# A decoder step on one core: searches spread over more slots, the mixer's second part alone between them, and nine gather buffers divided 5 and 4 instead of 4 and 5

## The chip, the cores and the metric

The kernel runs on 1 core of one Trainium2 chip. Its time is in device microseconds (us), from the start to the end of one execution. TensorE (PE) multiplies, VectorE (DVE) and ScalarE (ACT) compute, GpSimd (POOL) issues the gathers, SyncE (SP) issues the plain transfers, and 16 DMA engines move the data.

## The reference, cut to what matters

One decoder layer: a mixer (two recurrent branches, gated and merged, with an output projection) and then PEER, a retrieval of single-neuron experts. PEER makes the work that this change is about:

```python
def one(xb):                                      # per block of tokens
    q = (xb @ wq).reshape(TOKEN_BLOCK, 8, 2, 128)
    s = einsum('thcd,ckd->thck', q, subkeys)       # scores against 2 x 128 keys, 8 heads
    sv, si = lax.top_k(s, 16)
    cand = sv[:, :, 0, :, None] + sv[:, :, 1, None, :]
    cidx = si[:, :, 0, :, None] * 128 + si[:, :, 1, None, :]
    top_v, top_pos = lax.top_k(cand.reshape(.., 256), 16)
    eidx = take_along_axis(cidx, top_pos)          # 8 x 16 experts per token
    g = softmax(top_v)
    a = gelu(einsum('td,thkd->thk', xb, u_tab[eidx]))
    return einsum('thk,thkd->td', g * a, v_tab[eidx])
```

There are 1024 prompt tokens, 8 tiles of 128, and 8 sample tokens, which are tile 8. Each token needs 128 rows of `u_tab` and 128 rows of `v_tab`, of 4 KB each, so a tile of the prompt needs 128 gathers of 512 KB from each table.

## The kernel before, in words

The program has three parts. The first normalises, and the second runs the mixer for chunks 0 to 3 of the prompt and for the sample. The third, `merged`, does everything else at once: the mixer's second part (chunks 4 to 7 for 4 heads, 16 steps `m`), the output projection, norm and expert search of tiles 0 to 8, the gathers, and the sums over the gathered rows.

A *U row* is one gather of 128 experts, one for each token of a tile. VectorE multiplies it with the tile's normalised input and sums along it (L2478). A *V row* is one gather of the 128 experts of one token; TensorE multiplies it with a column of weights into the accumulators (L2112). V rows are multiplied in pairs: both halves of the pair's 1024 columns are done together, and only then are both buffers given back (`v_used`). There are `RU` U buffers and `RV` V buffers, used in turn; GpSimd issues all gathers in one order (L1932) and waits before each for its buffer.

All engines follow one list, `merged_schedule`. It is made of *slots*, 128 for each of 9 periods. In period -1 slot o holds only a U row of tile 0 (row o + 21, since 21 rows are gathered during the search of tile 0; none from slot 107 on). In period i, slot o holds V row o of tile i and U row o + 4 of tile i + 1, and slot number 128 (i + 1) + o. The last slot of a period also holds what turns the scores of a tile into weights (gelu, weigh, a transpose on TensorE at L2026, fills).

The other work, the background, is laid between the slots: a list of items gets a span of slots, and each item is put at the slot that answers to its share of the list's summed `COST`. A tile costs 122.0 of these units and the whole second part of the mixer 1252.8. Before the change, tile 1 has slots 0 to 119; then one list with tiles 2 and 3, the mixer and tile 4 has slots 128 to 503, so that the mixer stands from V row 56 of tile 0 to V row 90 of tile 2; tiles 5 to 8 have one period each.

A search handles the heads in a pipeline. Head t goes through `q` (query product on TensorE, copied by ScalarE), `qT` (transpose), `sc` (scores, TensorE, into one bank that VectorE must have read for the head before), `best`, `sums` and `pick` (VectorE). A tile begins with `tile_in` (SyncE loads the residual input and the mixed tile), `out` (output projection in four quarters), `norm2` and `x2_out`; `search_in` loads weights and parameters, for tile 0 and again for tile 4, since the mixer's weights lie in the same place in between.

Of the kernel before, what the change touches and what calls it, by code (L numbers as in the profile page):

```python
# [20 lines left out]
CHUNKS = T // P  # L21
# [1312 lines left out]

C1 = CHUNKS - C0
STEPS = HEADS * C1
RU = 4
RV = 5
V_LAG = 4
TILES = CHUNKS + 1  # L1340
RING = 5
# [10 lines left out]
def place(m):  # L1352
# [4 lines left out]
COST = {"out": 3.6, "norm2": 4.5, "hT": 2.4, "q": 3.6, "qT": 0.8, "sc": 0.8, "best": 2.4, "sums": 2.2, "pick": 2.6,  # L1357
        "softmax": 1.0, "idxT": 0.5, "p": 3.6, "gate": 2.0, "pre": 2.5, "t1": 1.5, "powers": 1.2, "conv": 1.0,
        "kq": 1.8, "tap": 1.2, "ev": 0.7, "y": 1.2, "ey": 0.7, "qk": 3.0, "s2": 3.0, "s2e": 1.2, "att": 1.5, "s3": 3.2,
        "num": 1.3, "squares2": 1.0, "cst": 1.3, "mix": 4.5, "s4": 0.8, "mT": 0.5}  # L1360


def begin_items(n):

    order = [("search_in", n, 0)] if n in (0, C0) else []
    return order + [("tile_in", n, 0)] + [("out", n, k) for k in range(4)] + [("norm2", n, 0), ("x2_out", n, 0)]


def search_items(n, after_head, ending):

    order = [("hT", n, 0)]
    for t in range(PH + 3):
        if t < PH:
            order += [("q", n, t)]
        else:
            third = len(ending) * (t - PH) // 3
            order += ending[third:len(ending) * (t - PH + 1) // 3]
        if t >= 3:
            order += [("best", n, t - 3)]
        if 1 <= t < PH + 1:  # L1380
            order += [("qT", n, t - 1)]
        if t >= 3:
            order += [("sums", n, t - 3)]
        if 2 <= t < PH + 2:
            order += [("sc", n, t - 2)]
        if t >= 3:
            order += [("pick", n, t - 3)] + after_head(t - 3)
    order += [("softmax", n, 0)]
    if n < CHUNKS:
        order += [("idxT", n, 0)]  # L1390
    return order
# [6 lines left out]
def mixer_items():  # L1398

    order = [("mixer_in", 0, 0)] + [("chunk_in", x, 0) for x in range(2)] + [("gain_in", 0, 0)]  # L1400
    order += [("w_in", 0, g) for g in range(NG)] + [("gates_in", x, 0) for x in range(2)] + [("state_in", 0, 0)]
    for g in range(NG):
        order += [("p", 0, 2 * g), ("p", 0, 2 * g + 1), ("ev", 0, g)]
        if g in (2, 3):
            order += [("gate", 0, g)]
    order += [("chunk_in", 2, 0)]
    for m in range(STEPS):
        x = m + 1

        def project(g):  # L1410
            if x == STEPS:
                return []
            more = [("w_in", x // C1 + 1, g)] if x % C1 == C1 - 1 and x + 1 < STEPS else []
            if g == NG - 1 and x + 2 < STEPS:
                more += [("chunk_in", x + 2, 0)]
            return [("p", x, 2 * g), ("p", x, 2 * g + 1)] + more

        def ahead(*items):
            return list(items) if x < STEPS else []

        last = m % C1 == C1 - 1
# [12 lines left out]
        if last:
            order += [("state_out", m // C1, 0)]
            if m + 1 < STEPS:
                order += [("state_in", m // C1 + 1, 0)]
        order += ahead(("gate", x, 3))
        if x < STEPS and x % C1 == C1 - 1 and x + 1 < STEPS:
            order += [("gain_in", x // C1 + 1, 0)]  # L1440
    return order


def rows_items():

    slots = []
    for i in range(-1, CHUNKS):
# [1 line left out]
        if i >= 0:  # L1449
            extra[36], extra[68] = [("fill", i, 2)], [("fill", i, 3)]  # L1450
        if 0 <= i < C0 - 2:
            extra[10] = [("h2_in", i + 2, 0)]
        if i == CHUNKS - 1:
            extra[2] = [("spread", CHUNKS, 0)]
            extra[38] = [("start", CHUNKS, 0)]
# [27 lines left out]
    return slots  # L1483


SOON = 1
EARLY = 3 * (PH - 1)


def merged_schedule():  # L1490
# [4 lines left out]
    def with_rows_in(items, n):  # L1495
        at = items.index(("x2_out", n, 0)) + 1
        return items[:at] + [("h2_in", n, 0)] + items[at:]
# [4 lines left out]
    def chain(tiles):  # L1502
        items = begin_items(tiles[0]) if tiles else []
        for n in tiles:
            items += search_items(n, lambda hd: [], begin_items(n + 1) if n + 1 in tiles else [])
        return items

    spans = [(with_rows_in(chain(range(1, SOON + 1)), 1), 0, SLOTS - 8),
             (chain(range(SOON + 1, C0)) + mixer_items() + with_rows_in(prepare_items(C0), C0), SLOTS, C0 * SLOTS - 8)]
    for n in range(C0 + 1, TILES):  # L1510
        items = prepare_items(n)
        lo = (n - 1) * SLOTS
        spans.append((with_rows_in(items, n) if n < CHUNKS else items, lo, lo + SLOTS - 10))
    work = [[] for _ in slots]
    for items, lo, hi in spans:
        cost = [COST.get(what, 0.0) for what, n, k in items]
# [3 lines left out]
            done_cost += c  # L1520
    for background, slot in zip(work, slots):
        order += background + slot
    return order


# [1082 lines left out]
```

How the kernel before makes its waits and increments, by code:

```python
    def __call__(self, ins):  # L56
        self.count += 1
        ins.then_inc(self.sem, 1)
        self.eng.wait_ge(self.sem, self.base + self.count)
        if self.mark is not None:
            self.eng.sem_inc(self.mark, 1)
# [136 lines left out]
        @block.gpsimd  # L198
        def _(pool):
            ident, mask = res["ident"], res["upper"]
            nc.gpsimd.memset(ident[:], 0.0).then_inc(ident_done, 1)
            nc.gpsimd.memset(rows[:], 0.0).then_inc(consts_done, 1)
            nc.gpsimd.memset(ones[:], 1.0).then_inc(consts_done, 1)
            nc.gpsimd.memset(mrun[:], 0.0).then_inc(consts_done, 1)
            nc.gpsimd.memset(res["eye8"][:], 0.0).then_inc(ident_done, 1)
            pool.wait_ge(ident_done, 2)
            pool.wait_ge(consts_done, 2)
            nc.gpsimd.affine_select(out=ident[:], in_=ident[:], compare_op=ALU.not_equal, fill=1.0,
                                    base=0, pattern=[[-1, P]], channel_multiplier=1).then_inc(ident_done, 1)
# [2 lines left out]
                                    base=0, pattern=[[1, P]], channel_multiplier=-1).then_inc(ident_done, 1)  # L212
            nc.gpsimd.affine_select(out=res["eye8"][:], in_=res["eye8"][:], compare_op=ALU.not_equal, fill=1.0,
                                    base=0, pattern=[[-1, NS], [1, NS]], channel_multiplier=0).then_inc(ident_done, 1)
            pool.wait_ge(hc_done, done(1))
            for g in range(NG):
                load_group(pool, io, res, g, 0)
# [1126 lines left out]
def after(eng, sem, count):  # L1346
    if count > 0:
        eng.wait_ge(sem, count)
```

## Time and profile before

| | |
|---|---|
| median of 3 runs | 4861.5 us (4853.7 to 4863.4) |
| the profiled execution | 4865.5 us, span 4863.6 us |
| TensorE busy | 3550.3 us, 73% of the span |
| VectorE busy | 2815.5 us, 58% |
| GpSimd busy | 2294.6 us, 47% |
| ScalarE busy | 618.0 us, 13% |
| gathers | 1129.45 MB of 1285.70 MB moved |

The shares are means over stretches with different limits, so the table only says that no engine is full over the whole span. The span is the time from the first to the last instruction of the program in the profile; the execution's own time is 1.9 us longer.

### The profile page before, as it was taken

The numbers are of one execution on the slowest core, as the hardware profiler recorded it, in microseconds if no ns is written. First come the engines' busy times: TensorE is split into PE (matmuls) and PEld (weight loads), VectorE is DVE, ScalarE is ACT, GpSimd is POOL, SyncE is SP. The second block draws the span as 40 slices with busy tenths as digits, with TensorE's granted clock in tenths as the row PEclk, the third lists the DMA queues.
The fourth block names the chain that finished last, engine by engine and source line by source line (L and its number), as shares of the span: only waits on it lengthen the run. The fifth ranks groups of instructions, "written<-read, shape, count | busy, mean of one in ns | idle before, by whom it ended". The sixth has DMA issues, their size and how long they took to land.

```text
span 4863.6 us, 37778 instructions
## 1 busy us (share of the span) xinstructions
PE 3550.3 (73%) x11523; PEld 1480.8 (30%) x11523; DVE 2815.5 (58%) x7587; ACT 618.0 (13%) x1261; POOL 2294.6 (47%) x2122
## 2 busy tenths in 40 slices
PE   5698989894433758979889885576577577676577
PEld 3353545353221333324333332122122122121111
DVE  4455655563877873546555563757646746756600
ACT  2111112120000002323233330000000000000000
POOL 0000000000355444647666662477777767777754
PEclk7798989896666879989999997799889998998899
DMA  4213132223577769989989887699999999999998
GB/s 150 56 40 124 51 112 74 89 74 140 167 261 233 259 212 315 348 299 345 358 297 383 311 302 265 235 377 383 365 349 384 378 348 371 384 382 385 356 318 292
DMA packets 454273, 1285.70 MB, mean 264 GB/s; under 512 B 77136, under 2 KB 160648, under 8 KB 452040
## 3 DMA queue, kind: packets, MB, share of 16 engines
q0 software_dynamic: 308768, 1129.45, 63.7%
q1 hardware_dynamic: 145320, 154.07, 9.7%
q8 instruction: 80, 1.31, 0.1%
q14 instruction: 105, 0.86, 0.0%
HBM read 1244.15 MB, written 39.20 MB: 264 GB/s over the span
## 4 chain that ended last, share of the span: by engine, by line
PE 20%; DMA 16%; POOL 14%; DVE 14%; issue 8%; SPq 4%; ACT 1%; DVEq 0%; POOLq 0%; ACTq 0%
DMA c_vb<-in_peer_v,c_idxT 10%; POOL c_vb L1932 7%; PE c_acc L2112 7%; PE c_pj L2050 7%; POOL c_ub L1932 7%; DVE c_ub L2478 4%; DMA c_ub<-in_peer_u,c_idx 3%; SPq L1851 3%; PE c_pj L1974 2%; PE c_pW L1999 2%; DMA out_p_n<-c_extra 1%; DVE c_extra L2333 1%; DVE c_extra L2329 1%; PE c_acc L2036 1%; DVE c_es L2335 1%
## 5 line engine op out<-in xcount | busy, mean ns | idle before, releaser
L2478 DVE CUSTOM_DVE_ANT_0 c_ub<-c_ub,c_h 128x1024 f32<-128x1024 f32 x1024 | 1240.9, 1224 | 925.7 <-DMA c_ub<-in_peer_u,c_idx 919.6
L2112 PE MATMUL c_acc<-c_vb,c_Z 128*32 128x512 f32 x4096 | 1378.4, 663 | 482.2 <-DMA c_vb<-in_peer_v,c_idxT 480.5
L1932 POOL DMA_INDIRECT c_vb<-in_peer_v,c_idxT x1024 | 1121.8, 1095 | 727.3 <-PE c_acc L2112 495.5
L1932 POOL DMA_INDIRECT c_ub<-in_peer_u,c_idx x1024 | 1115.5, 1089 | 726.1 <-DVE c_a L2478 382.7
L2112 PEld LDWEIGHTS c_acc<-c_vb,c_Z 128*32 128x32 f32 x4096 | 250.7, 115 | 1426.5 <-DMA c_vb<-in_peer_v,c_idxT 924.9
L2050 PE MATMUL c_pj<-weights,c_extra 128*128 128x512 f32 (+1 forms) x1280 | 538.0, 570 | 61.8 <-DMA weights<-in_w_in 33.2
L826 PE MATMUL b_pj<-weights,b_hcB 128*128 128x512 f32 (+1 forms) x1280 | 528.9, 571 | 1.1 <-ACT b_s_v L1054 1.1
L482 POOL DMA_DIRECT2D weights<-in_w_in x40 | 36.0, 911 | 672.5 <-PE b_pj L826 658.3
L2050 PEld LDWEIGHTS c_pj<-weights,c_extra 128*128 128x128 f32 x1280 | 242.2, 195 | 359.0 <-issue 352.9
L826 PEld LDWEIGHTS b_pj<-weights,b_hcB 128*128 128x128 f32 x1280 | 249.0, 197 | 256.8 <-issue 249.7
L2015 PE MATMUL c_pZ<-c_subT,c_extra 128*128 128x128 f32 (+1 forms) x288 | 61.8, 349 | 244.7 <-DVE c_extra L2297 244.7
L1999 PE MATMUL c_pW<-weights,c_extra 128*128 128x256 f32 (+1 forms) x720 | 199.3, 431 | 13.1 <-ACT c_extra L2148 6.8
L1974 PE MATMUL c_pj<-weights,c_extra 128*128 128x512 f32 x256 | 132.1, 670 | 99.4 <-issue 75.3
L892 PE MATMUL b_pj<-weights,hTs 128*8 128x512 f32 (+1 forms) x320 | 144.9, 619 | 30.5 <-DVE b_s_gateA L1235 19.3
L1999 PEld LDWEIGHTS c_pW<-weights,c_extra 128*128 128x128 f32 (+1 forms) x720 | 140.8, 204 | 72.7 <-issue 48.3
L2015 PEld LDWEIGHTS c_pZ<-c_subT,c_extra 128*128 128x128 f32 (+1 forms) x288 | 46.2, 224 | 284.0 <-issue 283.6
L2155 ACT ACTIVATE c_extra<-c_pW 128x256 f32<-128x256 f32 (+1 forms) x72 | 27.6, 383 | 758.8 <-PE c_pY L2008 702.2
L1974 PEld LDWEIGHTS c_pj<-weights,c_extra 128*128 128x128 f32 x256 | 53.7, 218 | 180.8 <-issue 180.8
L1999 PE MATMUL c_pW<-c_extra 128*128 128x256 f32 (+1 forms) x432 | 106.0, 382 | 0.0
L678 POOL DMA_DIRECT2D weights<-in_w_out x1 | 0.9, 882 | 209.1 <-PE b_pj L826 209.1
L2159 ACT ACTIVATE c_extra<-c_pY 128x256 f32<-128x256 f32 (+1 forms) x72 | 26.0, 361 | 562.1 <-PE c_pZ L2015 561.6
L1999 PEld LDWEIGHTS c_pW<-c_extra 128*128 128x128 f32 (+1 forms) x432 | 79.2, 183 | 17.2
(435 smaller groups left out, 3501.6 us busy)
## 6 DMA issues: line engine op xcount, KB each, us to landing
weights<-in_w_in POOLq DMA_DIRECT2D x32, 1024.0 KB, 8.1
weights<-in_w_in SPq DMA_DIRECT2D x32, 1024.0 KB, 23.6
c_ub<-in_peer_u,c_idx POOLq DMA_INDIRECT x1024, 6.2
c_vb<-in_peer_v,c_idxT POOLq DMA_INDIRECT x1024, 6.2
b_hcB<-hT_d SPq DMA_DIRECT2D x16, 512.0 KB, 4.9
b_s_C<-in_state_mlstm_c SPq DMA_DIRECT2D x8, 1024.0 KB, 12.6
out_s_c<-b_s_C SPq DMA_DIRECT2D x8, 1024.0 KB
c_extra<-hT_d SPq DMA_DIRECT2D x16, 512.0 KB, 7.2
```

Of the source, the lines that this page charges most:

```text
L826: last = nc.tensor.matmul(pj[g % 2][:, 0:WIDTH[g]], hc[:, b, k, :], w[g][:, k, :], start=(k == 0), stop=(k == KT - 1))
L892: last = nc.tensor.matmul(pj[g % 2][0:NS, 0:WIDTH[g]], res["hTs"][:, k, :], w[g][:, k, :], start=(k == 0), stop=(k == KT - 1))
L1851: sp.dma_start(w[group][:, :, at:at + width], io["w_in"].rearrange("(k p) n -> p k n", p=P) [:, :, first + h * width:first + (h + 1) * wid ...
L1932: nc.gpsimd.indirect_dma_start(out=out, out_offset=None, in_=io[table], in_offset=bass.IndirectOffsetOnAxis(ap=at, axis=0)).then_inc(loade ...
L1974: last = nc.tensor.matmul(pj[half][0:rows, :], src, wout[:, kt, half * 512:(half + 1) * 512], start=(kt == 0), stop=(kt == KT - 1))
L1999: last = nc.tensor.matmul(pW[0:rows, 0:2 * DK], hT[:, kt, 0:rows], from_wq[:, k * 2 * DK:(k + 1) * 2 * DK], start=(kt == 0), stop=(kt == K ...
L2015: last = nc.tensor.matmul(pZ[0:rows, c * NK:(c + 1) * NK], qT[:, c, 0:rows], subT[:, c, :], start=True, stop=True)
L2036: last = nc.tensor.matmul(to, ident[0:rows, 0:rows], xr[0:rows, half * 512:(half + 1) * 512], start=True, stop=False)
L2050: last = nc.tensor.matmul(pj[g_ % 2][:, 0:WIDTH[g_]], hc[:, b, kt, :], w[g_][:, kt, :], start=(kt == 0), stop=(kt == KT - 1))
L2112: last = nc.tensor.matmul(acc[half][j * SUB:(j + 1) * SUB, :], Z[:, lo:lo + SUB], vb[:, turn % RV, half * 512:(half + 1) * 512], start=Fal ...
L2329: last = nc.vector.tensor_tensor(hot[0:rows, c], bc(pi[0:rows, c, :], 2, TOPK), bc(iota[0:rows, :], 1, TOPK), ALU.is_equal)
L2478: nc.vector.tensor_tensor_reduce(ub[:, turn % RU, :], ub[:, turn % RU, :], h2[:, b, :], 1.0, 0.0, ALU.mult, ALU.add, a[:, b, k:k + 1]).the ...
```

## The change

Four things change. `RU` becomes 5 and `RV` 4. The background gets other spans: tiles 1 to 3 have slots 64 to 235 (from the middle of period -1 to V row 107 of tile 0), the mixer alone slots 236 to 447 (to V row 63 of tile 2), tile 4 slots 448 to 555, tile 5 slots 558 to 629; the later tiles stay where they are. A new item `pause` has a cost of 30 and no instruction: it leaves slots without background behind the loads of the mixer's weights and behind those for tile 4. And within a search the items of one turn stand in another order, `tile_in` stands ahead of `search_in`, and one load of h2 moves from slot 10 to slot 60.

```diff
-RU = 4
-RV = 5
+RU = 5
+RV = 4
...
-        "num": 1.3, "squares2": 1.0, "cst": 1.3, "mix": 4.5, "s4": 0.8, "mT": 0.5}
+        "num": 1.3, "squares2": 1.0, "cst": 1.3, "mix": 4.5, "s4": 0.8, "mT": 0.5, "pause": 30.0}
...
-    order = [("search_in", n, 0)] if n in (0, C0) else []
-    return order + [("tile_in", n, 0)] + [("out", n, k) for k in range(4)] + [("norm2", n, 0), ("x2_out", n, 0)]
+    order = [("tile_in", n, 0)] + [("search_in", n, 0)] if n in (0, C0) else [("tile_in", n, 0)]
+    if n == C0:
+        order += [("pause", n, 0)]
+    return order + [("out", n, k) for k in range(4)] + [("norm2", n, 0), ("x2_out", n, 0)]
...
     for t in range(PH + 3):
+        if t >= 3:
+            order += [("best", n, t - 3), ("sums", n, t - 3)]
+        if 2 <= t < PH + 2:
+            order += [("sc", n, t - 2)]
+        if 1 <= t < PH + 1:
+            order += [("qT", n, t - 1)]
         if t < PH:
             order += [("q", n, t)]
...
-        if t >= 3:
-            order += [("best", n, t - 3)]
-        if 1 <= t < PH + 1:
-            order += [("qT", n, t - 1)]
-        if t >= 3:
-            order += [("sums", n, t - 3)]
-        if 2 <= t < PH + 2:
-            order += [("sc", n, t - 2)]
-        if t >= 3:
             order += [("pick", n, t - 3)] + after_head(t - 3)
...
+    order += [("pause", 0, 0)]
...
-            extra[10] = [("h2_in", i + 2, 0)]
+            extra[60] = [("h2_in", i + 2, 0)]
...
-    spans = [(with_rows_in(chain(range(1, SOON + 1)), 1), 0, SLOTS - 8),
-             (chain(range(SOON + 1, C0)) + mixer_items() + with_rows_in(prepare_items(C0), C0), SLOTS, C0 * SLOTS - 8)]
+    spans = [(with_rows_in(chain(range(1, C0)), 1), SLOTS - 64, 2 * SLOTS - 20),
+             (mixer_items(), 2 * SLOTS - 20, C0 * SLOTS - 64),
+             (with_rows_in(prepare_items(C0), C0), C0 * SLOTS - 64, C0 * SLOTS + 44)]
     for n in range(C0 + 1, TILES):
         items = prepare_items(n)
-        lo = (n - 1) * SLOTS
-        spans.append((with_rows_in(items, n) if n < CHUNKS else items, lo, lo + SLOTS - 10))
+        lo = (n - 1) * SLOTS + (46 if n == C0 + 1 else 0)
+        spans.append((with_rows_in(items, n) if n < CHUNKS else items, lo, (n - 1) * SLOTS + SLOTS - 10))
```

How the order moves is seen best at three places. The first is the start of `merged` on SyncE. `c_vb<-in_peer_subkeys` are the keys, `c_extra<-in_peer_wq` is the part of the query weights with 3 MB, `c_extra<-in_x_prompt` and `c_extra<-mixT_d` are the two loads of tile 0. Before:

```order
L1767 DMA c_vb<-in_peer_subkeys 128x128 x2
L1768 DMA c_fg<-in_final_g 128x1024
L1769 DMA c_extra<-in_norm_g 128x1024
L1770 DMA c_extra<-in_peer_wq 128x3x2048
L1776 DMA c_extra<-in_x_prompt 128x1024
L1777 DMA c_extra<-mixT_d 128x1024
```

And with the change (line numbers are 4 higher there):

```order
L1780 DMA c_extra<-in_x_prompt 128x1024
L1781 DMA c_extra<-mixT_d 128x1024
L1771 DMA c_vb<-in_peer_subkeys 128x128 x2
L1772 DMA c_fg<-in_final_g 128x1024
L1773 DMA c_extra<-in_norm_g 128x1024
L1774 DMA c_extra<-in_peer_wq 128x3x2048
```

Tile 0's own loads have moved from the end of the six rows to their front.

The second place is TensorE in the search of tile 2, beside the V rows of tile 0. `c_pW<-weights` and `c_pW<-c_extra` are the query product of one head, `c_pY` its transpose, `c_pZ` its scores; four MATMUL `c_acc<-c_vb` are one pair of V rows. Before:

```order
L2112 MATMUL c_acc<-c_vb,c_Z 32x512 x4
L2008 MATMUL c_pY<-ident,c_extra 128x128 x2
L2015 MATMUL c_pZ<-c_subT,c_extra 128x128 x2
L1999 MATMUL c_pW<-weights,c_extra 128x256 x5
L1999 MATMUL c_pW<-c_extra 128x256 x3
L2112 MATMUL c_acc<-c_vb,c_Z 32x512 x4
L2008 MATMUL c_pY<-ident,c_extra 128x128 x2
```

And with the change, one head of tile 2:

```order
L2116 MATMUL c_acc<-c_vb,c_Z 32x512 x8
L2019 MATMUL c_pZ<-c_subT,c_extra 128x128 x2
L2012 MATMUL c_pY<-ident,c_extra 128x128 x2
L2116 MATMUL c_acc<-c_vb,c_Z 32x512 x4
L2003 MATMUL c_pW<-weights,c_extra 128x256 x5
L2003 MATMUL c_pW<-c_extra 128x256 x3
```

Between two heads there are now three pairs of V rows where there was mostly one, and the scores stand ahead of the transpose.

The third place is TensorE in one step of the mixer. `c_pj<-weights` are quarters and halves of the next step's projection, `c_pW<-ident,c_extra` at L2098 (L2102 with the change) is the transpose of the step's result. Before, from the first projections of a step on:

```order
L2050 MATMUL c_pj<-weights,c_extra 128x512 x8
L2112 MATMUL c_acc<-c_vb,c_Z 32x512 x4
L2050 MATMUL c_pj<-weights,c_extra 128x512 x4
L2112 MATMUL c_acc<-c_vb,c_Z 32x512 x4
L2050 MATMUL c_pj<-weights,c_extra 128x512 x4
L2112 MATMUL c_acc<-c_vb,c_Z 32x512 x4
L2050 MATMUL c_pj<-weights,c_extra 128x512 x8
L2112 MATMUL c_acc<-c_vb,c_Z 32x512 x4
```

And with the change:

```order
L2054 MATMUL c_pj<-weights,c_extra 128x512 x4
L2116 MATMUL c_acc<-c_vb,c_Z 32x512 x4
L2054 MATMUL c_pj<-weights,c_extra 128x512 x8
L2116 MATMUL c_acc<-c_vb,c_Z 32x512 x4
L2054 MATMUL c_pj<-weights,c_extra 128x512 x8
L2116 MATMUL c_acc<-c_vb,c_Z 32x512 x4
L2054 MATMUL c_pj<-weights,c_extra 128x512 x4
```

The same 24 projection matmuls have four pairs of V rows behind them before, and three with the change.

## Rows read from the trace of the kernel before

**Rows 1.** The page: its span, and from part 6 the V gathers' landing.
```profile
span 4863.6 us, 37778 instructions
...
c_vb<-in_peer_v,c_idxT POOLq DMA_INDIRECT x1024, 6.2
```
**Rows 2.** Busy time by stretch: length, engines in us, granted clock, DMA share, GB/s.
```profile
1295.00:1531.00 236.00, 70.45 (x240) 52.21 (x239) 190.60 (x477) 7.12 (x18) 132.04 (x108) 0.64 0.75 248
1531.00:1832.00 301.00, 186.37 (x712) 102.78 (x712) 229.86 (x772) 18.49 (x45) 133.10 (x122) 0.79 0.71 234
1832.00:2920.00 1088.00, 955.10 (x3138) 400.32 (x3138) 617.37 (x1595) 324.95 (x550) 660.52 (x579) 0.93 0.92 330
2920.00:3118.00 198.00, 99.47 (x377) 51.37 (x377) 110.11 (x366) 9.10 (x21) 64.66 (x62) 0.73 0.69 244
3118.00:3502.00 384.00, 262.82 (x776) 79.01 (x774) 232.12 (x573) 12.44 (x31) 280.60 (x261) 0.90 0.96 366
...
3876.00:4251.00 375.00, 260.18 (x758) 77.30 (x758) 230.78 (x571) 12.13 (x30) 273.07 (x257) 0.90 0.97 368
4251.00:4607.00 356.00, 239.45 (x750) 58.34 (x749) 229.36 (x571) 9.63 (x30) 270.48 (x253) 0.88 0.99 378
4607.00:4863.00 256.00, 193.92 (x568) 37.79 (x567) 21.79 (x62) 4.85 (x18) 137.44 (x144) 0.96 0.87 304
```
**Rows 3.** GpSimd in order of time, in period 6; in brackets the idle time before.
```profile
4379.38 0.94 POOL L1932 DMA_INDIRECT c_vb<-in_peer_v,c_idxT  x1 [0.30 <-issue]
4380.62 0.94 POOL L1932 DMA_INDIRECT c_ub<-in_peer_u,c_idx  x1 [0.30 <-issue]
```
**Rows 4.** Stretches of L2478 (U rows) alone: length, VectorE busy, clock, DMA, GB/s.
```profile
3876.00:4251.00 375.00, 156.53 (x256) 0.90 0.97 368
```
**Rows 5.** Stretches of L2112 (V rows) alone: length, matmuls, weight loads, clock.
```profile
1832.00:2920.00 1088.00, 307.76 (x1160) 59.46 (x1160) 0.93 0.92 330
```
**Rows 6.** What TensorE waited for from 1832 to 2920: us, times, longest.
```profile
PE c_pW L2098 <- DVE c_extra L2442: 40.8, 14, 6.0
PE c_pj L2050 <- DMA weights<-in_w_in: 33.2, 1, 33.2
...
PE c_acc L2112 <- DMA c_vb<-in_peer_v,c_idxT: 13.2, 12, 2.7
```
**Rows 7.** DMA issues from 1296 to 1520: KB and median us to landing.
```profile
c_ub<-in_peer_u,c_idx POOLq DMA_INDIRECT x103, 5.3
```
**Rows 8.** What GpSimd waited for from 1295 to 1832.
```profile
POOL c_ub L1932 <- DVE c_a L2478: 179.6, 82, 11.1
```
**Rows 9.** TensorE in order of time, at the start of tile 0.
```profile
1150.71 16.52 PE L1974 MATMUL c_pj<-weights,c_extra 128*128 128x512 f32 x32 [24.12 <-DMA c_extra<-mixT_d]
...
1178.93 4.49 PE L1999 MATMUL c_pW<-weights,c_extra 128*128 128x256 f32 x10 [1.27 <-ACT c_extra L2148]
...
1185.27 2.40 PE L1999 MATMUL c_pW<-weights,c_extra 128*128 128x256 f32 x10 [0.56 <-ACT c_extra L2155]
1187.51 1.46 PE L1999 MATMUL c_pW<-c_extra 128*128 128x256 f32 x6
...
1194.01 0.61 PE L2015 MATMUL c_pZ<-c_subT,c_extra 128*128 128x128 f32 x4
```
**Rows 10.** The queue of SyncE in order of time, at the start of `merged`.
```profile
1134.16 0.82 SPq L1767 DMA_DIRECT2D c_vb<-in_peer_subkeys  x2
...
1136.98 0.78 SPq L1777 DMA_DIRECT2D c_extra<-mixT_d  x1
```
**Rows 11.** GpSimd in order of time, in the last period.
```profile
4758.56 0.94 POOL L1932 DMA_INDIRECT c_vb<-in_peer_v,c_idxT  x1 [2.11 <-PE c_acc L2112]
4759.80 0.94 POOL L1932 DMA_INDIRECT c_vb<-in_peer_v,c_idxT  x1 [0.30 <-issue]
4761.78 0.94 POOL L1932 DMA_INDIRECT c_vb<-in_peer_v,c_idxT  x1 [1.04 <-PE c_acc L2112]
```
**Rows 12.** DMA issues from 4610 to 4840: median us to landing.
```profile
c_vb<-in_peer_v,c_idxT POOLq DMA_INDIRECT x121, 5.6
```
**Rows 13.** What TensorE waited for from 3130 to 3495.
```profile
PE c_acc L2112 <- DMA c_vb<-in_peer_v,c_idxT: 102.0, 78, 4.0
```

More of the change, by code:

```diff
@@ L1483, in rows_items @@
     return slots
-SOON = 1
 EARLY = 3 * (PH - 1)
@@ L1522, in merged_schedule @@
         order += background + slot
+    for n in range(CHUNKS):
+        for k in range(SLOTS):
+            assert order.index(("u", n, k)) > order.index(("pick", n, k // TOPK))
     return order
```

## The prediction

> **What bounds the kernel now.** I read the page first. All gathers together are two rows of 512 KB for each of 1024 slots, and from the moment they start the DMA engines fill up; a gather lands 6.2 us after its issue, in the median [rows 1]. Then I cut the span at places where the work changes, and read busy time and granted clock in each stretch [rows 2]. The reader should see three kinds of stretch there. From 3118 to 4607 DMA is at 0.96 to 0.99 and no engine is over 0.8: the gathers alone bound it. From 1832 to 2920, where the mixer's second part runs, TensorE is busy 955.1 of 1088 us with DMA at 0.92: both are nearly full. Before 1832 and from 2920 to 3118 nothing is full: DMA is at 0.69 to 0.75, and VectorE, which searches, at 191 of 236 us, 230 of 301 and 110 of 198. Those 735 us are where time lies idle. The pace of a full stretch: GpSimd needs 0.94 + 0.30 us per gather at least [rows 3], and the stretch from 4251 issues 253 in 356 us, 1.41 each with its boundary; I use 1.37.
>
> Next the unit costs. A search costs VectorE what is left of a period when its U rows are taken out: 230.8 - 156.5 = 74 us per tile, and a U row 156.5 / 128 = 1.22 us [rows 2, 4]. V rows in the mixer stretch cost TensorE 307.8 us for 1160 records, four to a row, so 290 rows of 1.06 us, so the mixer itself is 955 - 308 = 647 us [rows 2, 5]. Of TensorE's 133 idle us there the waits name 33 for the first weights, 41 for the heads' mix on VectorE and 13 for V rows [rows 6].
>
> **The change part by part.** A slot is one step of the schedule, with one V row and the U row of the next tile. I add up the stretch from the end of tile 0's search (1295) to the first V gather of tile 4 (3502), now 236 + 301 + 1088 + 198 + 384 = 2207 us, and then what lies around it.
>
> *64 slots with U rows alone.* 64 x 1.37 = 88 us. A U gather of that stretch lands in 5.3 us [rows 7] and its row takes 1.22, so five buffers allow one row per (5.3 + 1.2) / 5 = 1.3 us and don't bind. Then 43 U rows with three quarters of tile 1's search: VectorE 43 x 1.22 + 0.75 x 74 = 108 us; it managed 191 / 236 = 0.81 of this stretch before, where GpSimd, up to 1832, lost 180 us to U buffers that VectorE held [rows 8]; with a fifth buffer I take 0.86, 126 us. Then 21 slots without rows: the rest of that search and tile 2's first projection, 27 us. Together 241 us (220 to 260), against 236 now: nothing is won here by itself, only tile 2 has been begun.
>
> *V rows 0 to 107 of tile 0 with tiles 2 and 3.* Gathers: 216 x 1.37 = 296, with the tiles' loads 309 us. VectorE: 108 x 1.22 + 2 x 74 = 280, less 5 for tile 2's norm, counted above: 275. TensorE, at 70 us per tile in the stretch from 1295 [rows 2] and 1.06 per V row, 108 x 1.06 + 2 x 70 = 254, stays below both. Three engines in fixed orders, two of them nearly full: I divide by 0.9, 343 us. Bounds: 309 (all hidden) and 385 (0.8, as now).
> The clock is a reason for the upper side: it was granted at 0.64 from 1295 and at 0.79 from 1531, where TensorE had little to do, and at 0.93 in the mixer [rows 2]; ten passes of a query product took 4.49 us after the wait at 1178.93 and 2.40 us the next time [rows 9]. All V rows at the lower of its two levels, 1.2 GHz, would make 2 x 114 + 140 = 368 us, inside the bounds. The Trainium skill (TensorE: Matmul & The Clock Gate, "HAM oscillation") warns of just such waits between pieces of matmul work; by it the upper part of the range is likelier, and the clock of 0.64 agrees.
>
> *The mixer alone, 212 slots.* TensorE 647 + 212 x 1.06 = 872 us, gathers 424 x 1.37 = 581 plus the mixer's loads, so TensorE alone bounds it. The pause before the first projection is 30 of 1282.8 cost units, 5 slots, about 15 us; the weights took longer, so some 20 us of the 33 stay. I add 83 us idle in all (100 without the first wait now, less what the freer DMA gives back): 955 us. Bounds: 915 (0.95 busy) and 1000 (idle of 128 us as now).
>
> *Tile 4 with the pause, 108 slots.* Gathers 296, the reload of 13.5 MB at the 378 GB/s of a full stretch 36, together 332; at 0.94 it is 355 us (340 to 385). The pause of 30 / 152 x 108 = 21 slots, about 57 us, covers the output weights, which come third in their queue now, behind tile 4's own two loads.
>
> *Tile 5 and the rest, 84 slots.* 168 x 1.37 + 3 = 233, at 0.94 248, say 250 us (235 to 270).
>
> Sum: 241 + 343 + 955 + 355 + 250 = 2144 us, **63 less** than 2207.
>
> *The start.* Tile 0's two loads are issued first instead of behind the keys and 3 MB of query weights. The mixed tile was issued at 1136.98, 3 us after the first of the others [rows 10], and TensorE waited 24.12 us for it until 1150.71 [rows 9]; issued second and with nothing ahead but 0.5 MB I let it land 9 us earlier. The first scores now stand one query product earlier: 1194.01 against 1187.51 + 1.46, 5 us [rows 9]. **14 less** (0 to 20).
>
> The h2 load that moves from slot 10 to slot 60 I cost at nothing: its tile's first U row is at the period's end, 68 slots on; if it came late, that row and all behind it on VectorE would wait.
>
> *The buffers.* A V buffer is given back when its pair is multiplied. With five, the second row of a pair waits for the gather four before it; with four, the first row of a pair waits for the gather three before it. In the last period V rows stand alone, GpSimd issues two 1.24 us apart and then waits for TensorE [rows 11], and a gather lands in 5.6 us [rows 12]; 144 gathers from 4607 to 4848 are 1.67 us each, so four rows take about 6.6 us, 5.6 for landing and 1.0 for TensorE. With four buffers the same 6.6 plus one 1.24 step pass for four rows: 1.96 each, 128 x 0.31 = 40 us; emptier queues should land a little earlier (0.3 us), so I take **33 more**. Bounds: 0 and 40.
> The Trainium skill (DMA: Bandwidth & Descriptors, "Anatomy of one DMA") gives a transfer about 2.0 us fixed plus its bytes at 436 GB/s, which would be 3.2 us for 512 KB, an estimate of mine from that page; four buffers would then suffice even here. The row says 5.6 us, and the row decides for the forecast.
> In periods 3 to 6 the first row of a pair has three slots, 3 x 2.74 = 8.2 us, for 6.2 + 1.0; a query product of 3.7 us on TensorE (1185.27 to 1188.97 [rows 9]) can make it late, and with it the U gather behind it on GpSimd and the VectorE row that wants it; but five gathers are still queued at that moment, 5 x 1.37 = 6.9 us of work for DMA. I take 3 us per period, **12 more** (0 to 140).
>
> In all -63 - 14 + 33 + 12 = -32 us. The profiled execution took 4865.5 us (span 4863.6); the median shown is 4861.5, 4 us lower. 4861.5 - 32 is about **4830 us**.
>
> **The rivals.** *Four V buffers are too few everywhere* (slower). The place is the first V row of each pair wherever tiles are searched. A tile has eight query products and four quarters of the projection, 12 pieces of 3.7 us; slack is 1.0, so each could cost 2.7 us, 32 per tile, 227 over tiles 2 to 8. If the queued gathers cover only two thirds of it, 76 us instead of my 12 and 40 instead of 33: 4830 + 71 = 4901. It decides from 6 us per tile on. For it: that slack. Against it: within period 3 TensorE waited 102 us for V rows [rows 13], so it is seldom late. Chance 0.20.
> *The mixer does not run denser.* Its 16 steps keep their 1088 - 33 us because chains through VectorE and ScalarE, not TensorE, set them: +120, 4950. For it: the 41 us of waits for the mix. Against: TensorE at 0.88. Chance 0.12.
> *Searches nearly free.* VectorE and TensorE hide under gathers, the second step takes 309 and the mixer 915: -74, 4756. For it: period 4's search already hides at 0.97. Chance 0.20.
> *Landing shrinks with the load.* If a gather that meets fewer others lands 1.2 us earlier, in 4.4 us, four rows again take 6.6 us in the last period, and neither it nor the others lose anything: 4830 - 45 = 4785. The 5.6 us with DMA at 0.87 [rows 2, 12], hardly under the 6.2 of the whole, speak against it. The rule of the Trainium skill above would end here. Chance 0.06.
> *Gains and losses cancel*: the step with tiles 2 and 3 takes 375 us: 4862. Chance 0.06.
>
> **How the numbers follow.** My own case has 0.36, with a range of 4800 to 4860. A difference under 0.2%, 10 us, is about what a measurement of this kernel cannot tell from none. Of the 0.36, 0.29 lie below 4852 and 0.07 within it. Faster: 0.29 + 0.20 + 0.06 = 0.55; same: 0.07 + 0.06 = 0.13; slower: 0.20 + 0.12 = 0.32. The range leaves out the mixer's rival (0.12) and what lies below the cheapest searches: 4745 to 4920.
>
> **What would show it.** The first V gather near 1521 instead of 1531, with only U rows for 88 us after tile 0's search; the mixer's first projection near 1865 instead of 1840 and its last output transpose near 2820 instead of 2920, with TensorE over 0.9 busy; tile 4's first V gather near 3425; then periods of 374 to 380 us with GpSimd waiting for V buffers, and a last period near 275 us with 1.95 us per V row. Wrong would be: a mixer stretch over 1000 us; gathers below 0.9 of the DMA in periods 3 to 6; or a last period that still takes 240.

## The result and the profile after

The changed kernel takes 4932.8 us in the median of 4 runs (4927.4 to 4938.3), the kernel before, beside it, 4862.5: a ratio of 1.0136, 95% interval 1.0098 to 1.0175. It is slower, where I had forecast 4830 and at most 4920.

The page of the changed kernel: its span, the V rows on TensorE, the V gathers on GpSimd (busy us, mean ns, idle before them), and the V gathers' landing.
```profile
span 4925.5 us, 37787 instructions
...
L2116 PE MATMUL c_acc<-c_vb,c_Z 128*32 128x512 f32 x4096 | 1479.6, 684 | 679.7 <-DMA c_vb<-in_peer_v,c_idxT 678.9
...
L1936 POOL DMA_INDIRECT c_vb<-in_peer_v,c_idxT x1024 | 1128.5, 1102 | 994.8 <-PE c_acc L2116 777.7
...
c_vb<-in_peer_v,c_idxT POOLq DMA_INDIRECT x1024, 6.1
```
The span is 61.9 us longer than before, and a gather lands as late as in [rows 1]. GpSimd stood 778 us for V buffers that TensorE still held (496 before).

The stretches of the changed kernel, in the columns of [rows 2] (the engines are TensorE, its weight loads, VectorE, ScalarE and GpSimd), with boundaries where GpSimd issues the gathers: U rows alone, V rows 0 to 107 of tile 0, the mixer, tile 4, tile 5, then periods 4, 5, 6 and the last.
```profile
1270.00:1484.00 214.00, 65.01 (x229) 48.40 (x229) 175.22 (x407) 7.14 (x18) 133.80 (x107) 0.66 0.78 268
1484.00:1843.00 359.00, 263.10 (x919) 113.06 (x921) 290.02 (x896) 18.86 (x46) 235.14 (x215) 0.89 0.88 325
1843.00:2866.00 1023.00, 871.44 (x2831) 383.92 (x2827) 535.05 (x1468) 325.35 (x549) 469.23 (x425) 0.92 0.81 275
2866.00:3225.00 359.00, 232.31 (x682) 70.48 (x680) 208.45 (x547) 12.57 (x32) 233.61 (x217) 0.83 0.98 365
3225.00:3475.00 250.00, 184.16 (x585) 63.55 (x585) 172.14 (x470) 9.38 (x23) 180.04 (x168) 0.90 0.95 356
3475.00:3858.00 383.00, 262.05 (x758) 77.52 (x757) 231.13 (x571) 12.44 (x30) 276.48 (x256) 0.89 0.96 361
3858.00:4246.00 388.00, 262.10 (x762) 77.71 (x759) 231.42 (x571) 12.32 (x30) 276.77 (x256) 0.89 0.95 355
4246.00:4616.00 370.00, 251.66 (x755) 58.20 (x750) 229.83 (x571) 9.95 (x30) 277.85 (x253) 0.86 0.97 363
4616.00:4925.00 309.00, 205.42 (x562) 39.81 (x561) 21.78 (x62) 4.84 (x18) 137.32 (x144) 0.92 0.76 252
```
The five stretches up to 3475 make 2205 us where I had 2144 and the kernel before 2207. Periods 4 to 6 take 1141 against 1105 before, the last 309 against 256. The search of tile 0 ends 25 us earlier (1270 against 1295).

What TensorE waited for in the mixer's stretch of the changed kernel: us, times, longest.
```profile
PE c_pW L2102 <- DVE c_extra L2446: 36.6, 15, 4.5
PE c_pj L2054 <- DMA weights<-in_w_in: 27.9, 1, 27.9
PE c_pj L2054 <- ACT c_extra L2190: 27.2, 3, 10.6
PE c_acc L2116 <- DMA c_vb<-in_peer_v,c_idxT: 22.8, 10, 8.3
```
TensorE is busy for 871.4 us, as reckoned (872), but idle for 152 us instead of 83. Against [rows 6] the first weights and the mix are 5 and 4 us shorter, the V rows 10 longer, and 27 us are for projections that ScalarE has yet to clear the way for (22 before). The mixer has marks of its own on TensorE, from its first projection to its last output transpose. Between them, before and with the change:
```profile
1840.60:2920.00 1079.40, 955.10 (x3138) 400.29 (x3138) 617.37 (x1595) 324.95 (x550) 660.52 (x579) 0.93 0.92 330
```
```profile
1901.90:2872.90 971.00, 859.97 (x2805) 382.42 (x2808) 517.77 (x1431) 325.05 (x548) 456.11 (x412) 0.94 0.81 276
```
Here TensorE is idle for 111 us, and for 124 before. Of the 152 us, 47 lie before the first projection, which comes 59 us after the boundary at 1843.

GpSimd in order of time in the last period of the changed kernel, to be held against [rows 11]. The first row is one of the sample's V rows.
```profile
4805.38 0.94 POOL L1936 DMA_INDIRECT c_vb<-in_peer_v,c_idx_r  x1 [0.52 <-PE c_acc L2116]
4806.62 0.94 POOL L1936 DMA_INDIRECT c_vb<-in_peer_v,c_idxT  x1 [0.30 <-issue]
4811.40 0.94 POOL L1936 DMA_INDIRECT c_vb<-in_peer_v,c_idxT  x1 [3.84 <-PE c_acc L2116]
4813.09 0.93 POOL L1936 DMA_INDIRECT c_vb<-in_peer_v,c_idxT  x1 [0.75 <-PE c_acc L2116]
```
Where the kernel before waits 1 to 2 us for the next pair, this one waits up to 3.84 us. Its gathers land a little earlier there, as this row of DMA issues (4620 to 4895) shows beside [rows 12].
```profile
c_vb<-in_peer_v,c_idxT POOLq DMA_INDIRECT x118, 5.3
```

### The profile page after: what moved, and what is told of

The parts are those of the page before. It is cut to its first block, busy times and chain, and to the rows that moved or that the text cites. A ratio compares the mean times of both kernels' runs of the same rounds, so it can differ in the third digit from the quotient of the medians.

```text
span 4925.5 us, 37787 instructions
## 1 busy us (share of the span) xinstructions
PE 3617.1 (73%) x11523; PEld 1472.9 (30%) x11523; DVE 2816.6 (57%) x7587; ACT 619.8 (13%) x1261; POOL 2292.1 (47%) x2122
## 4 chain that ended last, share of the span: by engine, by line
PE 24%; DMA 20%; POOL 15%; DVE 9%; issue 7%; SPq 1%; ACT 0%; DVEq 0%; ACTq 0%; POOLq 0%
DMA c_vb<-in_peer_v,c_idxT 16%; PE c_acc L2116 10%; PE c_pj L2054 8%; POOL c_ub L1936 7%; POOL c_vb L1936 7%; DMA c_ub<-in_peer_u,c_idx 3%; PE c_pW L2003 3%; DVE c_ub L2482 3%; PE c_pj L1978 1%; DMA out_p_n<-c_extra 1%; SPq L1833 1%; PE c_acc L2040 1%; DVE c_extra L2337 0%; DVE c_extra L2333 0%; PE c_pY L2012 0%
## 5 line engine op out<-in xcount | busy, mean ns | idle before, releaser
L2116 PE MATMUL c_acc<-c_vb,c_Z 128*32 128x512 f32 x4096 | 1479.6, 684 | 679.7 <-DMA c_vb<-in_peer_v,c_idxT 678.9
L2482 DVE CUSTOM_DVE_ANT_0 c_ub<-c_ub,c_h 128x1024 f32<-128x1024 f32 x1024 | 1243.6, 1223 | 964.0 <-DMA c_ub<-in_peer_u,c_idx 957.2
L2116 PEld LDWEIGHTS c_acc<-c_vb,c_Z 128*32 128x32 f32 x4096 | 262.9, 116 | 1745.5 <-DMA c_vb<-in_peer_v,c_idxT 1230.4
L2054 PEld LDWEIGHTS c_pj<-weights,c_extra 128*128 128x128 f32 x1280 | 242.7, 194 | 335.9 <-issue 329.4
L2003 PE MATMUL c_pW<-weights,c_extra 128*128 128x256 f32 (+1 forms) x720 | 182.3, 404 | 4.0 <-ACT c_extra L2152 4.0
L1990 PE MATMUL c_pj<-ident,c_extra 128*128 128x128 f32 (+1 forms) x144 | 25.2, 344 | 113.7 <-DVE c_extra L2286 113.7
L2495 DVE CUSTOM_DVE_ANT_0 c_ub<-c_ub,c_h 128x1024 f32<-128x1024 f32 x8 | 9.9, 1234 | 140.8 <-DMA c_ub<-in_peer_u,c_idx_r 140.8
```

The lines of the kernel that those rows point to most:

```text
L2003: last = nc.tensor.matmul(pW[0:rows, 0:2 * DK], hT[:, kt, 0:rows], from_wq[:, k * 2 * DK:(k + 1) * 2 * DK], start=(kt == 0), stop=(kt == K ...
L2054: last = nc.tensor.matmul(pj[g_ % 2][:, 0:WIDTH[g_]], hc[:, b, kt, :], w[g_][:, kt, :], start=(kt == 0), stop=(kt == KT - 1))
L2116: last = nc.tensor.matmul(acc[half][j * SUB:(j + 1) * SUB, :], Z[:, lo:lo + SUB], vb[:, turn % RV, half * 512:(half + 1) * 512], start=Fal ...
L2482: nc.vector.tensor_tensor_reduce(ub[:, turn % RU, :], ub[:, turn % RU, :], h2[:, b, :], 1.0, 0.0, ALU.mult, ALU.add, a[:, b, k:k + 1]).the ...
```

## The experiments

The kernel before was run again beside each of four groups of experiments and took 4856.8, 4858.1, 4859.1 and 4864.4 us, so that all times can be set side by side to about 0.2%. Ratios are to it, with the 95% interval. The profile lines are those of one execution each.

**1. The two halves of the change apart.** First the new schedule with the old buffers, then the old schedule with the new buffers.
```diff
 # e1: changed kernel        # e2: kernel before
-RU = 5                     -RU = 4
-RV = 4                     -RV = 5
+RU = 4                     +RU = 5
+RV = 5                     +RV = 4
```


> The new schedule with the old division of the buffers (4 U, 5 V). Theory B (the fourth V buffer loses the time): periods 4 to 6 fall back from 383, 388 and 370 us to 374, 374 and 356, the last from 309 to 256, and the mixer stretch of 1023 us by 10 to 25, in all 90 to 115 us: 4820 to 4845 us, 0.4 to 0.8% under the kernel before. Theory S (the packed mixer and the moved searches lose it, the buffers little): at least 4900 us, and a last period within 20 us of 309.

> The old schedule with 5 U and 4 V buffers. Theory B: periods 4 to 7 as in the changed kernel, 89 us more than before, and 0 to 30 in periods 0 to 2: 4950 to 4985 us. Theory S: 4862 to 4885 us.

Measured: e1 4803.0 us, 0.9895 (0.9879 to 0.9912); e2 4967.0 us, 1.0216 (1.0195 to 1.0237). The schedule wins a full per cent by itself, more than I had forecast for the whole change, and the buffers lose over two. e2 lies where theory B had it, e1 17 us below its range. The theory that the schedule loses has fallen.

**2. Which buffer.** The new schedule with other numbers of buffers, and the old one with a fifth U buffer.
```diff
-RU = 5
-RV = 4
+RU = 5    # e3: 5 and 5;  e4: 3 and 6;  e7: 4 and 4;  e11: 4 and 6
+RV = 5    # e8: 5 and 5 in the kernel before
```


> The new schedule with five buffers for each (4 KB more per partition). Theory B: as with 4 U and 5 V, or up to 15 us less, since the fifth U buffer can help only where VectorE searches most, from 1270 to 1843: 4810 to 4845 us. Theory S: 4890 us or more.

> The new schedule with 3 U and 6 V buffers, three whole pairs. Theory B in its strict form (the row waits for the gather so many rows before): last period at 1.4 us per V row, the pace of DMA, near 225 us instead of 309; U rows then wait for (6.1 + 1.3) / 3 = 2.5 us per slot, under the 2.74 of a DMA-bound slot, so that periods 4 to 6 stay within 10 us of 374 if nothing else delays U rows: 4800 to 4850 us. If VectorE's searches need the U buffers, periods 4 to 6 take 400 us or more and the time is over 4880. Theory S: 4880 us or more, with a last period that falls anyway.

> The changed schedule with four U and four V buffers, so that it differs from the changed kernel (4932.8 us) by one U buffer alone and from the run with four U and five V (4803.0 us) by one V buffer alone. If the two buffers add up, the fifth U buffer is worth 28 us here too, as between the runs with five V buffers (4803.0 and 4774.8), and the V buffer 158: 4961, 4945 to 4975. If U buffers are worth nothing while V buffers are short (GpSimd's queue is one, and it stands at V rows): 4925 to 4940.

> The kernel before with a fifth U buffer and its five V buffers kept. If a U buffer adds the same under either schedule: 4857 less 28, 4815 to 4840, so that the schedule is worth 40 to 65 us with 5 and 5 as with 4 and 5. If the old schedule makes more of it (GpSimd lost 180 us to U buffers that VectorE held up to 1832), 4790 or less, and the new schedule's gain is then mostly what the U buffer alone would have given; if it makes nothing of it, 4850 to 4860.

> The changed schedule with four U and six V buffers, to be set beside 4 and 5 (4803.0 us) and 5 and 5 (4774.8). If V buffers bind as a count wherever there are rows, the sixth is worth some of what the fifth was (147 to 158 us): under 4790. If five are enough, because DMA at 0.97 in periods 4 to 6 and 0.92 in the last period leaves nothing to win, it is worth under 10 us: 4793 to 4810, and the U buffer is the better use of the 4 KB.

| U and V buffers | old schedule | new schedule |
|---|---|---|
| 4 and 4 | | e7: 4950.5, 1.0178 (1.0151 to 1.0204) |
| 5 and 4 | e2: 4967.0, 1.0216 | the change: 4932.8, 1.0136 |
| 4 and 5 | before: 4857 to 4864 | e1: 4803.0, 0.9895 |
| 5 and 5 | e8: 4832.7, 0.9949 (0.9933 to 0.9965) | e3: 4774.8, 0.9829 (0.9810 to 0.9848) |
| 4 and 6 | | e11: 4750.3, 0.9779 (0.9746 to 0.9812) |
| 3 and 6 | | e4: 4950.3, 1.0179 (1.0155 to 1.0204) |

Differences of two cells: the fifth V buffer is worth 158 us with five U buffers and 148 with four, under the old schedule 134; the sixth another 53. The fifth U buffer is worth 18 to 28 us, and the fourth 200 (e4 against e11). So a U and a V buffer add up nearly; a fifth U buffer brings little after the fourth, and V buffers still pay at six, though the sixth brings only a third of the fifth. In e11 I had left open that five V buffers might do; they don't. e7, e8 and e11 came as one of their cases had it; e3 came 35 us below its range, since the schedule wins more than I had reckoned (e1) and the fifth U buffer 28 us where I had 15 at most. e4 took the bad branch, though its periods 4 to 6 stayed under the 400 us named there: its last period is as short as e11's (231 us), and 77 of the 200 us are lost before the first V gather (issued at 1580, in e11 at 1503), where GpSimd waits 179 us for U buffers that VectorE holds, against 87.

Where the 158 us lie, the stretches of e3 (5 and 5) show, with boundaries at the slots from above (to within two V gathers).
```profile
1270.00:1486.00 216.00, 67.02 (x229) 49.07 (x229) 178.62 (x417) 7.16 (x18) 131.03 (x106) 0.64 0.77 266
1486.00:1829.00 343.00, 253.98 (x923) 110.48 (x923) 295.53 (x918) 18.90 (x46) 237.71 (x219) 0.92 0.91 348
1829.00:2812.00 983.00, 844.45 (x2782) 374.33 (x2782) 521.00 (x1425) 319.51 (x537) 478.33 (x422) 0.93 0.83 282
2812.00:3173.00 361.00, 237.38 (x721) 78.38 (x722) 212.82 (x562) 19.07 (x42) 226.02 (x217) 0.82 0.96 366
3173.00:3408.00 235.00, 174.44 (x586) 61.31 (x585) 174.08 (x477) 9.56 (x23) 181.39 (x169) 0.94 0.99 380
3408.00:3779.00 371.00, 247.64 (x756) 74.00 (x753) 230.67 (x571) 12.45 (x30) 275.67 (x257) 0.92 0.97 372
3779.00:4146.00 367.00, 249.27 (x759) 75.29 (x758) 230.39 (x571) 12.45 (x30) 272.79 (x257) 0.92 0.97 376
4146.00:4513.00 367.00, 249.96 (x749) 58.47 (x749) 229.59 (x571) 9.96 (x30) 282.69 (x253) 0.86 0.98 366
4513.00:4771.00 258.00, 189.42 (x568) 37.04 (x567) 21.72 (x62) 4.85 (x18) 139.47 (x144) 0.97 0.87 302
```
The changed kernel less this one: -2, +16, +40, -2, +15, +12, +21, +3 and +51, together 154 us, which is the difference of the spans (4925.5 - 4771.5). A third is in the last period. How much is the mixer's depends on the boundary: with more buffers GpSimd is further ahead of TensorE, and e3's stretch ends 27 us before the mixer's last output transpose, the changed kernel's 7 us before it. Between the mixer's own marks e3 takes 958 us, where the changed kernel takes 971:
```profile
1880.60:2839.10 958.50, 848.26 (x2806) 381.40 (x2810) 516.91 (x1431) 325.75 (x548) 468.89 (x412) 0.94 0.82 280
```
So of the row's 40 us 13 lie between the marks, nearly all of them busy time of TensorE (it is idle for 111 and 110 us), 7 before the first projection, and 20 are a matter of the boundary and belong as much to tile 4, whose row shows -2. With four U buffers the marks are 963 (e7) and 950 us (e1) apart, again 13.

The last period in e7 (4 V buffers) and in e11 (6), to be held against 258 with 5:
```profile
4659.00:4961.00 302.00, 207.76 (x567) 37.91 (x563) 21.77 (x62) 4.84 (x18) 138.76 (x144) 0.96 0.78 259
```
```profile
4516.00:4748.00 232.00, 184.16 (x570) 37.64 (x569) 22.70 (x65) 5.16 (x19) 139.21 (x144) 0.96 0.92 339
```
Each buffer more makes it shorter, 302, 258, 232, and DMA busier.

**3. Is it the pair, or the count?** While the second row of a pair is on its way, the first one's buffer is kept. Here TensorE does both halves of the first row, and gives its buffer back, before it waits for the second, for tiles 3 to 7: e5 with the change's buffers, e6 with 5 and 5.
```diff
-                    for half in range(2):
-                        for o in (k - 1, k):
+                    by_row = n >= 3
+                    for x in range(4):
+                        half, o = (x % 2, k - 1 + x // 2) if by_row else (x // 2, k - 1 + x % 2)
...
```


> The changed kernel with its five U and four V buffers; only TensorE's order within a pair of V rows of tiles 3 to 7 is another: both halves of the first row, then both halves of the second, so that the first row's buffer is given back before the second row has landed. Theory P (the loss comes from the pair: while its second row is on the way, the first one's buffer stands idle, so of four buffers only three have a gather under way): four are under way again as in the kernel before, the last period falls from 309 to about 260 us and 2.15 us per V row to 1.7, the periods from 3475 on give back 60 to 89 of 4933 us: 4845 to 4875. Theory C (the count of V buffers alone counts, whenever in a pair they come free) expects no gain, 4920 to 4940; and if two rows of a pair run beside each other on TensorE and now no longer do, more than that, up to 4990.

> The changed schedule with five U and five V buffers (4774.8 us as it stands) and the same order row by row within the pairs of tiles 3 to 7. Theory P: five gathers are under way instead of four, so the last period's rows go from 1.67 us to near GpSimd's 1.24 to 1.4 us and it loses 25 to 40 us, the periods before it a few more: 4725 to 4755. Theory C: 4765 to 4785, or more where TensorE gets slower by row.

Measured: e5 4878.8 us, 1.0043 (1.0027 to 1.0059); e6 4761.7 us, 0.9796 (0.9775 to 0.9818). The last period of e5 and of e6:
```profile
4592.00:4880.00 288.00, 232.44 (x567) 50.79 (x565) 21.73 (x62) 4.85 (x18) 137.65 (x144) 0.96 0.81 270
```
```profile
4514.00:4769.00 255.00, 217.89 (x569) 50.93 (x569) 23.11 (x65) 5.15 (x19) 139.97 (x145) 0.96 0.88 309
```
Neither theory holds alone. Giving rows back one by one returns 54 us to the changed kernel, so theory C (no gain) falls; but theory P wanted the last period at 260 and got 288, and of the 25 to 40 us that it promised with 5 and 5, 3 came in the last period (e6's whole gain is 13 us, and its interval overlaps e3's). The order could act only from tile 3 on, where the changed kernel is 102 us behind e3 (15 + 12 + 21 + 3 + 51). By the spans 45 of them came back (4925.5 - 4880.2), so the pair holds nearly half of the loss there, at least, since the new order also costs something. What the rest is, and how the 52 us before tile 3 divide between pair and count, these two runs don't show. The cost of rows in turn shows on TensorE, V rows in the last period (from 4549 of e3 and 4552 of e6):
```profile
L2116 PE MATMUL c_acc<-c_vb,c_Z 128*32 128x512 f32 x388 | 129.0, 601 | 41.6 <-DMA c_vb<-in_peer_v,c_idxT 41.2
```
```profile
L2118 PE MATMUL c_acc<-c_vb,c_Z 128*32 128x512 f32 x389 | 152.1, 613 | 17.3 <-DMA c_vb<-in_peer_v,c_idxT 16.8
```
The same number of matmuls keeps TensorE busy 152 us by row instead of 129.

**4. Is the mixer's stretch bound by TensorE?** With 5 and 5, the searches of tiles 1 to 3 are packed into fewer slots, and the mixer begins at slot 200 (e9) or 164 (e10) instead of 236.
```diff
-    spans = [(with_rows_in(chain(range(1, C0)), 1), SLOTS - 64, 2 * SLOTS - 20),
-             (mixer_items(), 2 * SLOTS - 20, C0 * SLOTS - 64),
+    spans = [(with_rows_in(chain(range(1, C0)), 1), SLOTS - 64, 2 * SLOTS - 56),   # e10: - 92
+             (mixer_items(), 2 * SLOTS - 56, C0 * SLOTS - 64),                     # e10: - 92
```


> The changed schedule with five U and five V buffers (4774.8 us), the searches of tiles 1 to 3 packed into slots 64 to 200 instead of 64 to 236, so that the mixer has 248 slots instead of 212. Theory T (the mixer's stretch is bound by TensorE, to which a slot more costs 1.06 us, while a slot of the searches' stretch costs gathers of 2.74 us, and VectorE can be packed as densely there as now, 0.86): the stretch with tiles 2 and 3 falls from 343 us for 108 slots to (2 x 74 + 72 x 1.22) / 0.86 = 274, the mixer's grows from 983 to 1021, in all 31 us less: 4735 to 4755. Theory W (the mixer's 139 us idle are waits of its own chains, and more V rows lie in them at no cost): the mixer stays near 990 and 60 us are won, 4710 to 4730. Theory D (the searches' stretch cannot be packed more densely, 0.86 of VectorE falls as gathers no longer fill the gaps): 4770 to 4790.

> The same with the searches of tiles 1 to 3 in slots 64 to 164 and 284 slots for the mixer. T: (2 x 74 + 36 x 1.22) / 0.86 = 223 us for the searches' stretch instead of 343 and 983 + 76 = 1059 for the mixer, in all 44 us less: 4720 to 4745. W: up to 120 us less, 4655 to 4700. D: 4775 to 4820.

Measured: e9 4750.8 us, 0.9776 (0.9748 to 0.9803); e10 4790.7 us, 0.9872 (0.9844 to 0.9900). U rows alone, the searches' stretch and the mixer, in e9 and in e10:
```profile
1270.00:1503.00 233.00, 77.37 (x264) 54.52 (x265) 193.75 (x485) 7.54 (x19) 132.75 (x106) 0.67 0.73 248
1503.00:1773.00 270.00, 189.68 (x745) 99.45 (x744) 230.83 (x752) 18.51 (x45) 157.26 (x145) 0.87 0.81 297
1773.00:2796.00 1023.00, 877.60 (x2926) 379.19 (x2926) 569.83 (x1526) 319.46 (x539) 561.15 (x495) 0.93 0.89 309
```
```profile
1270.00:1519.00 249.00, 88.99 (x298) 63.36 (x296) 201.90 (x524) 8.63 (x21) 133.85 (x106) 0.66 0.71 238
1519.00:1719.00 200.00, 133.35 (x560) 83.87 (x558) 176.74 (x638) 16.88 (x40) 83.61 (x77) 0.86 0.60 211
1719.00:2853.00 1134.00, 940.37 (x3105) 394.84 (x3105) 613.80 (x1590) 324.31 (x547) 640.59 (x564) 0.91 0.87 311
```
To slot 200 theory T is right: 270 and 1023 us where it said 274 and 1021, and VectorE was packed to 231 / 270 = 0.86 again. 36 slots more cost the mixer 40 us by these boundaries, 1.1 each; between its own marks it takes 985 us instead of 958, 0.75 each. That more V rows would cost it nothing (theory W) has fallen by either; theory T's 1.06 is met only roughly. T overlooked 17 us in the stretch of U rows, into which more of tile 1's search falls. To slot 164 T fails: the mixer takes 1134 us where 1059 was said, with 194 us idle. That stands 16 us above e3, as theory D had it, but for another reason, since the searches' stretch itself shrank to 200. Of the idle time, 60 us are projections that wait for ScalarE, as 41 in e3; the rest isn't settled.

**5. Both gains together**: the slots of e9 with 4 U and 6 V buffers.

> Both things that won: the searches of tiles 1 to 3 packed into slots 64 to 200, and the ten buffers split 4 U and 6 V (4750.8 and 4750.3 us apart, 4774.8 for neither with 5 and 5). The packing was worth 24 us with 5 and 5 and lies before 2800 us; the split lies behind 3400. If they add up: 4726, 4715 to 4740, the best of all. If the packed searches' stretch needs the fifth U buffer (there GpSimd also stands at U rows): 4740 to 4760, nothing won over either.

Measured: 4733.0 us, 0.9727 (0.9710 to 0.9744), the fastest of all: 2.7% under the kernel before, with ten buffers instead of nine. It is 17 us under e11, and e9 was 24 under e3; by the profiled executions it is 18 (4748.8 - 4731.0) and 19 (4771.5 - 4752.4), so the two gains add up.

## Why the prediction was wrong, step by step

The sum was right in total for the schedule, by errors that cancel, and wrong for the buffers. Its own terms, in us:

| part | predicted | after | e3: one V buffer more |
|---|---|---|---|
| start of tile 0 | -14 | -25 | |
| U rows alone | 241 | 214 | 216 |
| V rows 0 to 107, tiles 2 and 3 | 343 | 359 | 343 |
| the mixer alone | 955 | 1023 | 983 |
| tile 4 | 355 | 359 | 361 |
| tile 5 | 250 | 250 | 235 |
| periods 4 to 6 | 1105 + 9 | 1141 | 1105 |
| last period | 256 + 33 | 309 | 258 |

*The buffers* are the step that failed: 45 us in all, measured 154 by the spans and 158 by the medians. Three parts of it were wrong. The place: I reckoned with a V buffer from period 3 on and gave it no price in the searches' stretch and in the mixer, where it is 16 and 40 by the boundaries of the table. In the mixer the pairs wait in TensorE's order behind its work, a buffer comes back late and GpSimd, which issues in one order, stands; in the mixer's stretches of the changed kernel and of e3:
```profile
POOL c_vb L1936 <- PE c_acc L2116: 413.2, 95, 36.4
```
```profile
POOL c_vb L1936 <- PE c_acc L2116: 349.8, 85, 36.7
```
These 63 us more of waiting are not 63 us of time; how they lengthen the mixer is not shown. The cover: for periods 3 to 6 I counted on five queued gathers to hide a late pair, 3 us per period; the stretch with tile 5, in period 3, lost 15, periods 4 to 6 lost 12, 21 and 3. And the last period: 33 became 51 (44 in e7, whose clock was 0.96 there and not 0.92). From its first to its last V gather, 136 gathers into V buffers take 292.5 us in the changed kernel, 241.8 in e3 and 216.1 in e11. Times the buffers that makes a buffer's turn, from one gather into it to the next, 8.6 us with four, 8.9 with five and 9.5 with six. I had 7.84 for four: the landing, one step of 1.24, and 1.0 for TensorE, a rest that I got by taking the landing off four rows. Those four rows were too short, since 8 of the 144 gathers that I divided by are U rows of the sample, which take no V buffer. By the measured turn the rest is 8.6 - 1.24 - 5.3 = 2.1 us. By the code the pair's first buffer goes back after three of the pair's four multiplications and the second after four, not both together; how the 2.1 us divide was not read off. The landing did shrink by 0.3 us as I had assumed, and much too little to matter. My estimate of 3.2 us from the Trainium skill (DMA: Bandwidth & Descriptors, "Anatomy of one DMA"), by which four buffers suffice, does not hold for gathers under way together: they land in 5.3 us, and even the sixth buffer still won 53 us.

*The mixer alone* failed too, by a smaller size: even with the fifth V buffer its stretch takes 983 us, 28 over my 955, 139 of them idle instead of 83, and 844 busy instead of 872. I began from 100 us idle without the first weights, and that was misread: the wait for them ended at 1840.60,
```profile
1840.60 9.46 PE L2050 MATMUL c_pj<-weights,c_extra 128*128 128x512 f32 x16 [33.24 <-DMA weights<-in_w_in]
```
so only 8.6 of its 33 us lie in the stretch from 1832, and 124 us are left, not 100. On balance 14 of them were won back (110 are idle between the marks in e3, with DMA at 0.82 instead of 0.92), where I took 37 from a freer DMA. The waits in e3:
```profile
PE c_pW L2102 <- DVE c_extra L2446: 33.2, 15, 3.8
PE c_pj L2054 <- DMA weights<-in_w_in: 30.3, 1, 30.3
PE c_pj L2054 <- ACT c_extra L2190: 26.3, 3, 10.8
PE c_pj L2054 <- ACT c_extra L2194: 14.6, 2, 8.3
```
The pause saves 3 us of the first weights' 33, not 13, and the projections, packed closer, wait 41 us for ScalarE's copies (22 before). Between the marks the mixer was nearly as forecast: 958 us in e3, 971 with the change, where I had named 1865 and 2820. That TensorE sets the pace there held roughly: 1.06 us per slot in my sum, 0.75 to 1.1 in e9.

*The start and U rows alone* gave more than I took. The mixed tile's wait ended 17 us earlier than in [rows 9], 6 of which came from the part before `merged`, which the change does not touch:
```profile
1133.83 17.01 PE L1978 MATMUL c_pj<-weights,c_extra 128*128 128x512 f32 x32 [12.99 <-DMA c_extra<-mixT_d]
```
The stretch with U rows alone took 214 us, under my bound of 220: the first 64 slots took 104 us where I had 88, the 43 U rows behind them 106 where I had 126, and the first V gather was issued 2 us later, where I had 27 for slots without rows. The run with four U buffers (e1) took 232 and e3 216, so 16 us are the U buffer's. *The steps with tiles 2 and 3, tile 4 and tile 5* came within 16, 4 and 0 us with the change; tile 5's 250 is luck, since 15 of it are the buffers', and in e3 the three are 0 and 6 over and 15 under. The clock, my reason for the upper side of the first of them, was granted at 0.89 there and at 0.92 in e3, well over the 0.64 and 0.79 that I had started from. These errors cancel: without any loss to buffers my sum is 4785, and e3 is 4774.8.

Of the rivals, "four V buffers are too few everywhere" was right, and more so than its 116 us (71 over my 45). I had held against it that TensorE seldom waits for V rows within a period [rows 13]. That wait says only how late a row is for TensorE while the rest moves at its pace. The price of a buffer stands nearer to GpSimd's waits, which put gathers off for both tables: 778 us for V buffers on the page of the changed kernel and 584 on that of e3, 194 us for 154 of time.
```profile
L1936 POOL DMA_INDIRECT c_vb<-in_peer_v,c_idxT x1024 | 1127.2, 1101 | 816.2 <-PE c_acc L2116 584.2
```
"The mixer does not run denser" came true by 28 of its 120 us in e3, through waits for VectorE and ScalarE, as it had named them. "Searches nearly free" fell: their stretch took 343 us even in e3, not 309.

## What to carry to other kernels

Price a buffer by its whole turn (issue, landing, wait for its partner and its place in the consumer's order, release): pace is turn over count wherever the producer waits for a release, and it stays so until another limit ends it (the turn itself grew with the count here, from 8.6 to 9.5 us). Read the turn from a stretch where that wait is plain, and apply it in every stretch, above all where the consumer is busy with other work. When a change joins a schedule and a division of buffers, run the two apart: here one won 1.1% and the other lost 2.2%, and each buffer's worth came out of a small table.

## What the runs showed of the hardware

Two matmuls of a pair of V rows go to different groups of 32 columns and run beside each other: 388 records of 601 ns are 233 us of work in 129 us of busy time; with the halves of one row behind each other, 389 of 613 ns are 238 us in 152. The profile models the ends of matmuls, so the ratio is rough. The Trainium skill (TensorEngine Tiling (Array Packing), "Tiling Modes") says that column tiles work independently, and the trace agrees. And gathers land only a little later when more are under way: in the last period 5.3 us with four V buffers, 5.7 with five (e3) and 6.0 with six (e11), while the rate went from 252 GB/s to 302 and 339. The rows of e3 and of e11:
```profile
c_vb<-in_peer_v,c_idxT POOLq DMA_INDIRECT x128, 5.7
```
```profile
c_vb<-in_peer_v,c_idxT POOLq DMA_INDIRECT x128, 6.0
```
